# Dilated attention of a two-block transformer kernel: sixteen steps of small TensorE bursts regrouped into fewer, larger ones

**Profiler page.** The page is one execution under the profiler, slowest core; times in us unless marked ns, Lnnn a source line. Parts: engine busy times, 40 slices in busy tenths (PEclk is TensorE's granted clock), DMA queues, the critical chain, the costliest instruction groups (busy, mean ns, idle before and its releaser), DMA issues.

```text
span 2035.2 us, 31849 instructions
## 1 busy us (share of the span) xinstructions
PE 2012.8 (99%) x12178; PEld 1775.9 (87%) x12178; DVE 1475.5 (72%) x2458; ACT 908.7 (45%) x1601; POOL 9.7 (0%) x23
## 2 busy tenths in 40 slices
PE   9999999999999999999999999999999999999998
PEld 7888899988889898898897899998888778999887
DVE  6646999843784766757757899973488979999534
ACT  4225555532623323323334665542343576555323
POOL 0000000000000000000000000000000000000000
PEclk9999999999999999999999999999999999999999
DMA  5862422232125142151241222233222123323421
GB/s 183 118 116 83 145 104 103 103 145 96 70 103 146 63 115 91 65 145 63 75 133 63 104 104 104 103 110 138 103 95 73 63 104 104 111 99 115 150 84 62
DMA packets 43451, 211.36 MB, mean 104 GB/s; under 512 B 4007, under 2 KB 7112, under 8 KB 21976
## 3 DMA queue, kind: packets, MB, share of 16 engines
q1 hardware_dynamic: 29008, 181.48, 24.9%
q10 hardware_dynamic: 13416, 25.81, 4.7%
q0 software_dynamic: 928, 2.70, 2.6%
HBM read 187.43 MB, written 9.96 MB: 97 GB/s over the span
## 4 chain that ended last, share of the span: by engine, by line
PE 93%; DVE 3%; ACT 2%; issue 1%; DMA 0%; DVEq 0%; ACTq 0%; SPq 0%
PE bank L1991 52%; PE bank L2113 27%; PE bank L2034 5%; PE bank L2378 2%; PE bank L2336 2%; PE bank L2354 1%; PE bank L2023 1%; DVE c L1806 1%; DVE work L1171 1%; PE bank L2523 0%; PE bank L2395 0%; ACT w_hi L618 0%; PE bank L2548 0%; DVE work L1236 0%; DVE h L1239 0%
## 5 line engine op out<-in xcount | busy, mean ns | idle before, releaser
L1132 DVE TENSOR_TENSOR w_lo<-w_raw,w_hi 128x2048 fp32r<-128x2048 f32 (+1 forms) x95 | 178.0, 1884 | 237.2 <-ACT w_hi L618 237.2
L618 ACT ACTIVATE w_hi<-w_raw 128x2048 fp32r<-128x2048 f32 (+1 forms) x81 | 148.0, 1828 | 355.4 <-PE bank L1991 315.1
L1991 PE MATMUL bank<-x_hi,w_hi 128*128 128x512 f32 x704 | 284.4, 404 | 0.0
L1991 PE MATMUL bank<-x_hi,w_lo 128*128 128x512 f32 x704 | 274.9, 390 | 0.0
L1991 PE MATMUL bank<-x_lo,w_hi 128*128 128x512 f32 x704 | 274.3, 390 | 0.0
L2113 PE MATMUL bank<-form_hi,f_hi 128*128 128x256 f32 x864 | 244.7, 283 | 1.9 <-ACT kept L753 1.9
L2113 PE MATMUL bank<-form_lo,f_hi 128*128 128x256 f32 x864 | 244.5, 283 | 0.0
L2113 PE MATMUL bank<-form_hi,f_lo 128*128 128x256 f32 x864 | 244.5, 283 | 0.0
L1991 PE MATMUL bank<-ring_hi,w_hi 128*128 128x512 f32 (+1 forms) x542 | 208.1, 384 | 0.0
L1991 PE MATMUL bank<-ring_lo,w_hi 128*128 128x512 f32 (+1 forms) x542 | 207.9, 384 | 0.0
L1991 PE MATMUL bank<-ring_hi,w_lo 128*128 128x512 f32 (+1 forms) x542 | 207.9, 384 | 0.0
(11 more groups left out here) (256 smaller groups left out, 4234.0 us busy)
## 6 DMA issues: line engine op xcount, KB each, us to landing
w_raw<-w_all SPq DMA_DIRECT2D x167, 1024.0 KB, 4.8
qk<-qk_next ACTq DMA_DIRECT2D x32, 384.0 KB, 10.9
h_save<-h ACTq DMA_DIRECT2D x3, 2048.0 KB, 12.5
h<-h_save ACTq DMA_DIRECT2D x3, 2048.0 KB, 8.6
w_raw<-w_all SPq DMA_DIRECT2D x6, 256.0 KB, 6.8
h<-x_t SPq DMA_DIRECT2D x3, 512.0 KB, 7.8
skew<-erow POOLq DMA_DIRECT2D x8, 192.0 KB, 8.7
out_t<-h SPq DMA_DIRECT2D x3, 512.0 KB, 3.0
```

The source lines that it names most:

```text
L618: ins = nc.scalar.activation(w_hi[slot(u)][:, part], w_raw[u % 2][:, part], ACT.Copy, scale=1.0 if g is None else g)
L1132: ins = v.tensor_tensor(w_lo[p][:, part], raw, hi, ALU.subtract)
L1991: ins = mm(out, b if flip else a, a if flip else b, start=start and n == 0, stop=stop and n == 2, **kw)
```

**Old kernel.**

| | before |
|---|---|
| time, median of 3 | 2037.16 us (2036.52 to 2038.82) |
| the profiled execution: time, span | 2037.03 us, 2035.2 us |
| TensorE matmuls (PE) | 2012.8 us busy, 99% |
| VectorE (DVE) | 1475.5 us busy, 72% |
| ScalarE (ACT) | 908.7 us busy, 45% |
| mean granted TensorE clock | 0.997 of full speed |
| the chain that ended last | PE 93%, DVE 3%, ACT 2% |

**Computes.**

```python
s = einsum("brhnqd,brhnkd->brhnqk", qb, kk)     # scores of a block of 128 queries and 256 keys
s = where(mask, s, NEG_INF)
m = max(s, axis=-1); p = exp(s - m[..., None]); l = sum(p, axis=-1)
o = einsum("brhnqk,brhnkd->brhnqd", p, vv) / l[..., None]
lse = m + log(l)
...
wts = softmax(stack(lses, axis=0), axis=0)      # the three branches are merged by their sums
o = einsum("gbsh,gbshd->bshd", wts, stack(outs, axis=0))
return o.reshape(B, S, N_HEADS * HEAD_DIM) @ w_o
```

**Change tried.** The steps of a pair are regrouped. Scores of items 0 to 3 are made in one step, over four banks instead of two, and scores of 4 to 7 in two steps. Turnings and products with the values go by two items in a step, with a step between that holds no attention work (or FACTORPERM alone); the two turned items of one head lie side by side in one bank. The turned values are copied back over the item's own probabilities, so that the single tile `pt` is gone, and items 4 to 7 get a slot each. Waits are redone to match: VectorE's copies wait for the turning of both items of a two, and a later turning waits for the copies of the two before.

```diff
--- before.py
+++ after.py
@@ -216,10 +216,10 @@
 
 
 
-PAIR_STEPS = (["S0"], ["S1"], ["S2"], ["S3"], ["MAXPERM", "S4"], ["T4", "S5"], ["V4", "T5", "S6"],
-              ["V5", "T6", "S7"], ["V6", "T7", "FACTOR"], ["V7", "FACTORPERM"], ["T0"], ["V0", "T1"],
-              ["V1", "T2"], ["V2", "T3"], ["V3"], ["OUT"])
-SCORED = {"S0": (0, 1), "S1": (), "S2": (2, 3), "S3": (), "S4": (4, 5), "S5": (), "S6": (6,), "S7": (7,)}
+PAIR_STEPS = (["S0", "S2"], ["S1"], [], [], ["MAXPERM", "S4"], [], ["T4", "T5", "S6", "S7"], [],
+              ["V4", "V5", "T6", "T7", "FACTOR"], ["FACTORPERM"], ["V6", "V7", "T0", "T1"], [],
+              ["V0", "V1", "T2", "T3"], [], ["V2", "V3"], ["OUT"])
+SCORED = {"S0": (0, 1), "S1": (), "S2": (2, 3), "S4": (4, 5), "S6": (6,), "S7": (7,)}
 ITEM_ORDER = {4: 0, 5: 1, 6: 2, 7: 3, 0: 4, 1: 5, 2: 6, 3: 7}
 GROUP_STEPS = [(pair, names) for pair in range(2) for names in PAIR_STEPS]
 
@@ -356,13 +356,12 @@
 
         ACC, TMP, RQ = 0, 3, 5
         p0 = sb("p0", [P, 2, 4, 256], at=work_at)
-        pq = sb("pq", [P, 2, 256], at=4 * S * 4 + work_at)
-        pt = sb("pt", [P, 2, 256], at=5 * S * 4 + work_at)
-        r_pre_p = r_pre[:].rearrange("p (a k) -> p a k", a=2)
+        dilated = [sb(f"dilated{n}", [P, 2, 256], at=(4 + n) * S * 4 + work_at) for n in range(2)]
+        dilated += [row.rearrange("p (a k) -> p a k", a=2) for row in (r_pre[:], o_t[:, KC - 1, :])]
 
         def p_slot(it, a):
 
-            return p0[:, a, it, :] if it < 4 else pq[:, a, :] if it % 2 == 0 else r_pre_p[:, a, :]
+            return p0[:, a, it, :] if it < 4 else dilated[it - 4][:, a, :]
 
         ln_l = sb("ln_l", [P, 2, S], at=work_at)
         pt2 = sb("pt2", [P, 4, S], at=work_at)
@@ -535,7 +534,11 @@
 
         def scores_of(it, a, lo):
 
-            return bank[a][:, 256 * (it % 2) + lo:256 * (it % 2) + 256]
+            return bank[a + (4 if it in (2, 3) else 0)][:, 256 * (it % 2) + lo:256 * (it % 2) + 256]
+
+        def turned_of(it, a, lo=0):
+
+            return bank[4 + a][:, 256 * (it % 2) + lo:256 * (it % 2) + 256]
 
 
         def piece(n):
@@ -1615,8 +1618,6 @@
                         m0 = lo if it < 4 else P
                         n = 2 * (it % 4) + a
                         dve.wait_ge(at_scores, cnt(8, 2 * (it // 2) + a + 1))
-                        if it >= 6:
-                            dve.wait_ge(at_trans, cnt(16, 2 * (it - 6) + a + 1))
                         v.tensor_tensor_reduce(p_slot(it, a)[:, lo:256], scores_of(it, a, lo),
                                                mask_b[:, m0:m0 + 256 - lo], -1.0,
                                                -NEG if it < 4 else nm0r[:, n:n + 1], ALU.add, ALU.min,
@@ -1634,19 +1635,15 @@
                     k = ITEM_ORDER[it]
                     lo = P if it == 0 else 0
                     for a in range(2):
-                        dve.wait_ge(at_trans, cnt(16, 2 * k + a + 1))
-                        if k:
-                            dve.wait_ge(at_av, cnt(16, 2 * (k - 1) + a + 1))
+                        dve.wait_ge(at_trans, cnt(16, 2 * (2 * (k // 2) + 1) + a + 1))
+                        src, dst = turned_of(it, a, lo), p_slot(it, a)[:, lo:256]
                         if it < 4:
                             c = (256 - lo) // P
-                            src = bank[4 + a][:, lo:256].rearrange("p (c i r) -> p c r i", c=c, r=4)
-                            dst = pt[:, a, lo:256].rearrange("p (c r i) -> p c r i", c=c, r=4)
+                            src = src.rearrange("p (c i r) -> p c r i", c=c, r=4)
+                            dst = dst.rearrange("p (c r i) -> p c r i", c=c, r=4)
                             if c == 1:
-                                v.tensor_copy(dst[:, 0], src[:, 0]).then_inc(at_ptcopy, 1)
-                            else:
-                                v.tensor_copy(dst, src).then_inc(at_ptcopy, 1)
-                        else:
-                            v.tensor_copy(pt[:, a, :], bank[4 + a][:, 0:256]).then_inc(at_ptcopy, 1)
+                                src, dst = src[:, 0], dst[:, 0]
+                        v.tensor_copy(dst, src).then_inc(at_ptcopy, 1)
                 elif name == "FACTOR":
                     dve.wait_ge(at_c0, cnt(1, 1))
                     for j in range(4):
@@ -2318,8 +2315,13 @@
                     first = int(name[1])
                     if first % 2:
                         return
-                    for a in range(2):
-                        if first:
+                    if first == 2:
+                        if pair:
+                            pe.wait_ge(at_ptcopy, cnt(16, 0))
+                        else:
+                            pe.wait_ge(v12_taken, 3 * group + 2)
+                    elif first:
+                        for a in range(2):
                             pe.wait_ge(at_negmax, cnt(16, 2 * (first - 1) + a + 1))
                     parts = []
                     for it in (first, first + 1):
@@ -2333,7 +2335,7 @@
                         for a in range(2):
                             rows_ = slice(HD * a, HD * a + HD)
                             at = 256 * (t % 2) + lo
-                            ins = mm(bank[a][:, at:at + keys.stop - keys.start], qk[rows_, 4 * br + pair, t * P:(t + 1) * P],
+                            ins = mm(bank[a + (4 if first == 2 else 0)][:, at:at + keys.stop - keys.start], qk[rows_, 4 * br + pair, t * P:(t + 1) * P],
                                      qk[rows_, 4 * br + 2 + pair, keys], start=True, stop=True)
                             if n == len(parts) - 1:
                                 ins.then_inc(at_scores, 1)
@@ -2346,12 +2348,10 @@
                         else:
                             pe.wait_ge(at_exp, cnt(16, 2 * it + a + 1))
                         src = p_slot(it, a)
-                        if k:
-                            pe.wait_ge(at_ptcopy, cnt(16, 2 * (k - 1) + a + 1))
-                        elif pair == 0:
-                            pe.wait_ge(v12_taken, 3 * group + 2)
+                        if k > 1:
+                            pe.wait_ge(at_ptcopy, cnt(16, 4 * (k // 2)))
                         for c in range(1 if it == 0 else 0, 2):
-                            ins = nc.tensor.transpose(bank[4 + a][:, c * P:(c + 1) * P],
+                            ins = nc.tensor.transpose(turned_of(it, a)[:, c * P:(c + 1) * P],
                                                       src[:, c * P:(c + 1) * P], ident[:])
                         ins.then_inc(at_trans, 1)
                 elif name[0] == "V":
@@ -2369,7 +2369,7 @@
                             br = 0 if it < 4 else 1 + c
                             tile = t - 1 + c if it < 4 else t
                             vv = v1s[br][:, tile, pair, a * HD:a * HD + P]
-                            rhs = pt[:, a, c * P:(c + 1) * P]
+                            rhs = p_slot(it, a)[:, c * P:(c + 1) * P]
                             if it < 4:
                                 out = bank[6 + a][:].rearrange("p (r n) -> p r n", r=4)[:, :, 32 * t:32 * t + 32]
                                 rhs = rhs.rearrange("p (r i) -> p r i", r=4)
```

**After the run.** The edit cost 0.61% of the run time.

The changed kernel is slower: 2048.85 us (median of 4, 2048.78 to 2048.99) against 2037.63 us of the kernel before on the same chip, a ratio of 1.0061 with a 95% interval of 1.005 to 1.0073. The profiled execution took 2048.78 us, its span is 2047.0 us, 11.8 us longer than before.

The account below looks back on a forecast made before the run. The prediction took TensorE, 99% busy, to bound the kernel. From 2037.2 us it took 3.6 us for fewer bursts and 1 us for vanished waits, and added 6.5 us of waiting at FACTORPERM: about 2039 us, range 2032 to 2045.

Parts of the forecast that it names:

- the price put on FACTORPERM's wait: FACTORPERM, alone in its step, waits for VectorE's four copies and FACTOR: 0.8 us in each of 8 pairs, about 6.5 us.
- elsewhere the distances between steps are long enough: In the attention's steps other than FACTORPERM's, the regrouping was taken to add no waiting; no time was added for them.
- the other side of the sum: Savings on TensorE in the attention: 3.6 us from fewer bursts and at most 1 us from vanished waits.
- leaving a burst costs 0.09 us: First product after an attention burst takes 0.32 us, others 0.23 us; five bursts fewer in 8 pairs save 3.6 us.
- The 1 us for waits that may vanish: TensorE's few waits inside the attention might vanish with the regrouping, worth 1 us at most.
- the other side that I gave: VectorE is ready in time for FACTORPERM, only savings remain, about 2032 us; faster by over 0.2% was given 0.27.

**Why the prediction was wrong.**

I forecast 2039 us (2032 to 2045), within 0.2% of before; it is 2048.85, 0.61% slower than before.

The main cause: TensorE, which limits this kernel, waits for VectorE at FACTORPERM in every pair: eight small products that read what VectorE copies in FACTOR. With the turnings (TensorE transposes) done by twos, four copies (1.4 us) and FACTOR (0.7 us) follow the turnings of items 6 and 7, and the values of item 7, which used to lie between, now come behind. The waits are 7.8 us in all, and after the three longest TensorE runs 3.4 us each at half its clock (granted 0.50 to 0.51). With that one wait removed and all else left in place the kernel took 2034.31 us, ratio 0.9988 to before; with the values of items 6 and 7 put back ahead of FACTORPERM it took 2035.38 us, ratio 0.9999.

The step that failed is the price put on FACTORPERM's wait: 6.5 us in the sum, 14.3 us in the traces. The mechanism was named rightly. What was wrong is the claim beside it, that elsewhere the distances between steps are long enough, and the counting of a wait as its idle time alone. On the other side of the sum, 4.6 us were to be saved and 2.3 us were.

Point by point:

- The forecast that FACTORPERM stands uncovered and waits some 0.8 us in each of 8 pairs, 6.5 us: right in mechanism, and near in sum (7.8 us of idle time) by luck, since no wait is near 0.8 us. There are 0.28 us in three first pairs, 1.98 us in three second pairs, 0.52 us in the two pairs of the fourth group. I had looked at one first pair and multiplied. There I counted VectorE 0.79 us late, from the start of the product behind the turning; by the end of the turning itself in the same rows it was 0.55 us. After the change, counted from that product, the copies begin 0.52 us late in a first pair and 2.22 us late in a second; in the fourth group they are hardly late (0.07 us), but there six products stand ahead of FACTORPERM instead of nine. With FACTOR moved ahead of the copies the long waits fell to 0.6 to 0.7 us and the loss was gone (ratio 1.0), so the copies are the link that I had named.
- "Elsewhere the distances between steps are long enough": this is what made the long waits long. I had checked TensorE's distances, not the order in which ScalarE and VectorE meet the merged scores. Scores of four items put eight maxima and eight exponentials ahead of the split of the next weights. ScalarE began that split at 699.97 us (696.06 before), VectorE stood 3.94 us for it, and came late to everything after, up to FACTOR. That also made new waits of products for their weights: three of 0.47 us and one of 1.2 us. With the scores of items 2 and 3 put back into a step of their own the long waits fell to 0.87 us, the waits for weights vanished and the ratio fell from 1.0061 to 1.0026.
- The price of a wait was only its idle time in my sum. In the trace a short wait of 0.28 us made its pair 0.6 us longer (49.4 against 48.8 us with the wait removed): the idle time is counted from the modelled end of the last matmul, whereas matmuls otherwise start 0.23 us apart and overlap. A long one of 1.98 us made its stretch, from that pair's first score to the next group's, 3.82 us longer (87.87 against 84.05): 1.98 us, a little for the same reason, and about 1.7 us for 3.4 us at half clock. Three such stretches are an estimated 5.1 us that my sum did not have.
- The Trainium skill, page "TensorE: Matmul & The Clock Gate", section "HAM oscillation — how this bites in real kernels", says that waits can throw TensorE back to half rate and that the loss is the throttled time times one half. The trace agrees on the size: beyond its wait of 1.98 us, a second pair with 3.4 us at a granted 0.51 became 1.84 us longer, lost overlap included.
- The forecast that leaving a burst costs 0.09 us, so that 40 bursts fewer give 3.6 us: too small. A first pair that is free of waits takes 48.8 us where it took 49.5 us, 0.7 us for five bursts, by which I estimate 5.6 us for eight pairs. Adding up starts in that pair, the 144 products take 33.8 us instead of 34.6: the first after a burst takes 0.095 us more than 0.227, the next eight about 0.03 us together, and the last before scores some 0.09 us.
- The 1 us for waits that may vanish, and the other side that I gave, about 2032 us if VectorE is in time: that case was made in the run with the wait removed, which took 2034.31 us. The wait of 0.3 us at MAXPERM vanished and the one at the end of the attention fell from 2.7 to 2.3 us, but the new waits for weights are 2.6 us of idle time. So of the estimated 5.6 us only 2.3 us are left in the traces.

The sum as measured, in the stretch of the attention: 2.3 us won, 14.3 us lost to FACTORPERM's wait and its half-clock stretches, 12.0 us slower (548.7 against 536.7). Of the 14.3 us, 7.8 are idle time, 5.1 the estimate for half clock, and the rest I put down to lost overlap.

The busy shares on the page of the profile hide this: TensorE is busy 98% of the span where it was 99%, and its busy time even rose from 2012.8 to 2015.3 us, since matmuls at half clock count as busy. The Trainium skill, page "Perfetto Trace Analysis", section "Identifying the Most-Contended Engine", warns that the busy share of matmuls is a poor measure of how near TensorE is to its limit; the trace agrees. The chain that ended last does show it, with TensorE's part down from 93% to 88%.

**What to carry to other kernels.**

Merging small bursts on the engine that limits saves a little each time (here about 0.14 us a burst), but the work of the other engines that answers a burst is merged with it, and an instruction on the limiting engine that depends on the end of that work needs more cover, not less: keep independent work between producer and consumer, as moving the values of items 6 and 7 ahead of FACTORPERM did here. When steps of one list set the order on several in-order engines, look for each engine at what now stands in front of what is urgent (here exponentials ahead of a weight split), and in every repetition with a different neighbourhood, not in one of them.

**What the runs showed of the hardware that I had not expected.**

A wait of 1.98 us, with FACTORPERM's eight small products behind it, was followed about 2 us after its end by 3.4 us at half clock, in all three groups. In all four executions of the changed kernel the mean granted clock is 0.995 and the times lie within 0.21 us, so it seems to come each time. Waits of 0.87 us and less in the same place, in the runs with the scores apart or FACTOR first, were followed by none. The length of one wait does not decide it alone: at the end of the attention the kernel with the values of items 6 and 7 put back ahead of FACTORPERM waited 2.14 us and kept its full clock, and so did the one with FACTOR first, after 2.15 us. Three stretches of the former, the wait lying in the first:

```profile
1112.00:1117.68 5.68, 3.54 (x21) 2.71 (x19) 4.63 (x8) 4.39 (x6) 0.00 (x0) 1.00 0.51 185
1117.68:1121.00 3.32, 3.32 (x14) 2.65 (x15) 2.79 (x5) 2.63 (x3) 0.00 (x0) 1.00 0.11 15
1121.00:1125.00 4.00, 4.00 (x19) 3.19 (x17) 4.00 (x7) 3.33 (x6) 0.00 (x0) 1.00 0.62 250
```

The changed kernel waited 1.97 us at the same place and lost its clock soon behind (0.53 in the second of these stretches), and the kernel before, after 2.73 us, lost it at the first product (last line):

```profile
1125.00:1130.70 5.70, 3.73 (x17) 2.74 (x15) 4.82 (x8) 4.32 (x7) 0.00 (x0) 1.00 0.51 184
1130.70:1134.30 3.60, 3.60 (x10) 2.81 (x9) 1.87 (x4) 2.01 (x2) 0.00 (x0) 0.53 0.43 130
1134.30:1138.00 3.70, 3.70 (x17) 3.00 (x16) 3.39 (x7) 2.52 (x5) 0.00 (x0) 1.00 0.37 157
...
1117.60:1120.90 3.30, 3.30 (x8) 2.62 (x9) 1.94 (x3) 2.41 (x2) 0.00 (x0) 0.50 0.05 10
```

Nor does the fall need a wait. In the changed kernel sixteen matmuls with a 1x1 result keep TensorE busy from 604.5 to 607.3 us, and from 608.6 to 611.8 us the granted clock is 0.50; the kernel before does the same there. And the same wait can end either way: a 1.61 us wait late in the second block was followed by half clock in the run with FACTORPERM's wait removed (0.51 from 1607.6 us, products 0.43 us apart instead of 0.23), but not in the kernels before and after. What decides was not tried and stays open.
